# The order of the first loads and of the first k/v projections in a hybrid attention and convolution layer

### What does this kernel compute?

```python
h = rms_norm(x, pre_norm_g[l])
p = h @ w_in[l] + b_in[l]                                 # (B, S, IN_COLS)
q, k, v, g_attn, glu_val, glu_gate, g_conv = jnp.split(p, SPLIT_POINTS, axis=-1)
q = partial_rope(q.reshape(B, S, N_HEADS, HEAD_DIM), cos, sin)
k = partial_rope(k.reshape(B, S, N_KV_HEADS, HEAD_DIM), cos, sin)
...
attn = sliding_window_attention(q, k, v, sinks[l]) * jax.nn.silu(g_attn)
conv = conformer_conv(glu_val, glu_gate, ...) * jax.nn.silu(g_conv)
y = jnp.concatenate([attn, conv], axis=-1) @ w_out[l] + b_out[l]
x = x + rms_norm(y, post_norm_g[l])
```

### What was edited?

The SyncE queue asks for the third x tile (number 2) only when the first half of the k/v weights has landed, and for the fourth (number 3) behind it; the k/v bias goes in front of both. In the list, `KV.0` and `KV.1` now stand in front of the third tile's transposes `B.2`, and the work on k and v that follows from them moves ahead too. No operation is added or left out.

```diff
--- before.py
+++ after.py
@@ -253,12 +253,12 @@
 
 
 SEQ_A = """
-SQ.0 SQ.1 N.0 B.0 N.1 Eb.0 SQ.2 TAB.0 B.1 Ea.0 Ea.1 Eb.1 SIN.0 N.2 B.2 Ea.2 Eb.2 SQ.3 KV.0 N.3 KV.1 KV.2 K1.0 K1.1
-K2.0 B.3 Ea.3 K1.2 QA.0 K2.1 Eb.3 K2.2 QA.1 K3.0 K3.1 K3.2 KT.0 KT.1 KE.0 KT.2 QA.2 KE.1 KE.2 QA.3 KV.3 QB.0
-K1.3 SQ.4 QB.1 QF.0 K2.3 QR.0 QT.0 N.4 QB.2 QF.1 SQ.5 B.4 QR.1 QT.1 QF.2 K3.3 QB.3 Eb.4 Ea.4 N.5 QR.2 QT.2
-KT.3 QA.4 KE.3 SQ.6 QF.3 B.5 QR.3 QT.3 QB.4 Eb.5 Ea.5 N.6 SQ.7 QA.5 QF.4 B.6 QR.4 QT.4 N.7 QB.5 Ea.6 SQ.8 Eb.6
-B.7 QF.5 QA.6 Ea.7 QR.5 QT.5 Eb.7 N.8 QB.6 QF.6 B.8 QR.6 QT.6 QA.7 Ea.8 Eb.8 QB.7 KV.4 QF.7 QR.7 QT.7 KV.5
-K1.4 K2.4 K3.4 KV.6 K1.5 K2.5 KT.4 K3.5 KE.4 KV.7 K1.6 K2.6 KT.5 K1.7 KE.5 KV.8 K3.6 K2.7 K3.7 K1.8
+SQ.0 SQ.1 N.0 B.0 N.1 Eb.0 Ea.0 TAB.0 B.1 KV.0 Ea.1 Eb.1 SIN.0 KV.1 SQ.2 K1.0 K1.1 K2.0 N.2 B.2 Ea.2 Eb.2 SQ.3
+K2.1 K3.0 KT.0 KV.2 N.3 KE.0 B.3 Ea.3 K1.2 QA.0 Eb.3 K2.2 QA.1 K3.1 K3.2 KT.1 KT.2 QA.2 KE.1 KE.2 QA.3 KV.3
+QB.0 K1.3 SQ.4 QB.1 QF.0 K2.3 QR.0 QT.0 N.4 QB.2 QF.1 SQ.5 B.4 QR.1 QT.1 QF.2 K3.3 QB.3 Eb.4 Ea.4 N.5 QR.2
+QT.2 KT.3 QA.4 KE.3 SQ.6 QF.3 B.5 QR.3 QT.3 QB.4 Eb.5 Ea.5 N.6 SQ.7 QA.5 QF.4 B.6 QR.4 QT.4 N.7 QB.5 Ea.6 SQ.8
+Eb.6 B.7 QF.5 QA.6 Ea.7 QR.5 QT.5 Eb.7 N.8 QB.6 QF.6 B.8 QR.6 QT.6 QA.7 Ea.8 Eb.8 QB.7 KV.4 QF.7 QR.7 QT.7
+KV.5 K1.4 K2.4 K3.4 KV.6 K1.5 K2.5 KT.4 K3.5 KE.4 KV.7 K1.6 K2.6 KT.5 K1.7 KE.5 KV.8 K3.6 K2.7 K3.7 K1.8
 """
 SEQ_B = ("KT.6 KE.6 KT.7 KE.7 K2.8 K3.8", "KT.8 KE.8")
 
@@ -714,12 +714,12 @@
                 cx.dma('sp', pos_i.ap, pos_t, s_c2, W=[pos_i], nowait=True)
                 cx.dma('sp', cpa.ap, cpack_d[:, 0:NCA], s_c, W=[cpa], nowait=True)
                 order = [1, 2, 3, 4, 5, 6, 7, 8, 0]
-                for n in (1, 2):
-                    p1_load(0, order[n], n, bufs)
+                p1_load(0, order[1], 1, bufs)
                 cx.dma('sp', bkv.ap, bqkv_d[:, 1024:1280], s_bkv, W=[bkv])
-                p1_load(0, order[3], 3, bufs)
                 for h, sem in ((0, s_kvw), (1, s_kvw2)):
                     cx.dma('pool', kvh[h].ap, wv(w_in, 1024, 256, 8 * h, 8), sem, R=[bufs[0][0]], W=[kvh[h]])
+                p1_load(0, order[2], 2, bufs, R=[kvh[0]])
+                p1_load(0, order[3], 3, bufs)
                 for i in range(4):
                     cx.dma('pool', wq0f[i].ap, wv(w_in, 256 * (i // 2), 256, 8 * (i % 2), 8), s_wq[i], W=[wq0f[i]])
                 p1_load(0, order[4], 4, bufs, R=[wq0f[2]])
```

### Where does the old version spend its time?

How to read it: one execution, slowest core, us unless ns; L and a number is a source line. 1 busy time by engine, 2 the same in 40 slices (tenths; PEclk the granted TensorE clock), 3 DMA queues, 4 the chain that set the end, 5 groups by cost and what they waited for, 6 DMA issues and landing times.

```text
span 1062.2 us, 17338 instructions; the slowest of 8 cores (1047.0 to 1062.2 us)
## 1 busy us (share of the span) xinstructions
PE 1009.4 (95%) x6682; PEld 533.8 (50%) x6682; DVE 544.5 (51%) x921; ACT 409.7 (39%) x1003; POOL 212.9 (20%) x216
## 2 busy tenths in 40 slices
PE   4999999999999999989999999989999699999996
PEld 2785445555555444445445644555555444444443
DVE  5475204577784474266455530256777428433334
ACT  4441126565664370154221222646556335302111
POOL 1180001244454200000000000023544340000000
PEclk9999999999999999999999999999999899999999
DMA  8988545598997999887697343368899966983555
GB/s 216 217 164 143 100 80 84 138 189 172 176 215 175 217 158 169 230 182 172 112 156 134 60 74 69 63 155 170 166 206 171 211 161 123 181 172 52 74 78 114
DMA packets 68403, 156.70 MB, mean 148 GB/s; under 512 B 45681, under 2 KB 46065, under 8 KB 57969
## 3 DMA queue, kind: packets, MB, share of 16 engines
q0 software_dynamic: 8928, 80.74, 46.2%
q1 hardware_dynamic: 59394, 74.85, 27.7%
HBM read 188.99 MB, written 36.83 MB: 213 GB/s over the span
## 4 chain that ended last, share of the span: by engine, by line
PE 66%; DVE 13%; DMA 10%; ACT 7%; issue 3%; SPq 1%; POOL 1%; ACTq 0%; DVEq 0%; POOLq 0%
PE psum L1290 16%; PE psum L1171 10%; PE psum L901 10%; PE psum L668 5%; PE psum L947 5%; PE psum L957 4%; ACT arena L1060 4%; DMA arena<-x_ext 4%; PE psum L1259 3%; DMA arena<-w_out 2%; PE psum L1001 2%; DVE arena L1047 2%; PE psum L664 2%; DVE psum L1039 2%; PE psum L651 1%
## 5 line engine op out<-in xcount | busy, mean ns | idle before, releaser
L1290 PE MATMUL psum<-arena 128*128 128x512 bf16 x960 | 208.8, 379 | 0.0
L1290 PEld LDWEIGHTS psum<-arena 128*128 128x128 bf16 x960 | 93.6, 98 | 111.4
L947 PE MATMUL psum<-arena 128*128 128x352 bf16 (+1 forms) x768 | 124.2, 316 | 0.0
L957 PE MATMUL psum<-arena 128*128 128x352 bf16 (+1 forms) x768 | 120.7, 310 | 0.0
L1060 ACT ACTIVATE arena<-psum,arena 128x128 f32<-128x128 f32 x256 | 94.3, 368 | 53.4 <-DVE arena L1050 33.7
L1171 PE MATMUL psum<-arena 128*128 128x512 bf16 x512 | 111.5, 379 | 0.0
L901 PE MATMUL psum<-arena 128*128 128x512 bf16 x512 | 111.3, 379 | 0.0
L947 PEld LDWEIGHTS psum<-arena 128*128 128x128 bf16 x768 | 73.7, 99 | 43.5 <-issue 7.0
L957 PEld LDWEIGHTS psum<-arena 128*128 128x128 bf16 x768 | 75.2, 98 | 37.8
L1308 ACT ACTIVATE arena<-arena 128x2048 bf16<-128x2048 f32 x15 | 28.7, 1910 | 152.2 <-DVE arena L1293 152.2
L1039 DVE COPY_PREDICATED psum<-arena,psum 128x1024 f32<-128x1024 uint16 x32 | 38.7, 1211 | 88.2 <-PE psum L1033 88.2
(11 more groups left out here) (143 smaller groups left out, 1277.4 us busy)
## 6 DMA issues: line engine op xcount, KB each, us to landing
arena<-w_in POOLq DMA_DIRECT2D x12, 2048.0 KB, 15.7
arena<-x_ext SPq DMA_DIRECT2D x18, 1024.0 KB, 13.3
arena<-w_in POOLq DMA_DIRECT2D x15, 1024.0 KB, 11.7
out<-arena POOLq DMA_DIRECT2D x15, 1024.0 KB, 8.8
arena<-w_out POOLq DMA_DIRECT2D x6, 2048.0 KB, 21.9
scr<-arena SPq DMA_DIRECT2D x16, 264.0 KB, 5.0
arena<-scr SPq DMA_DIRECT2D x16, 264.0 KB, 4.0
arena<-scr SPq DMA_DIRECT2D x16, 263.8 KB, 4.9
```

The source lines that it names most:

```text
L947: cx.op('pe', lambda e, k=k: e.matmul(out=bank[bv][:, 0:n], lhsT=wbuf.ap[:, k, o:o + 128], rhs=xv[:, k, st:st + n], start=(k == 0), stop=( ...
L957: cx.op('pe', lambda e, k=k: e.matmul(out=bank[bg][:, 0:n], lhsT=wbuf.ap[:, k, o + 128:o + 256], rhs=xv[:, k, st:st + n], start=(k == 0), ...
L1290: cx.op('pe', lambda e, k=k: e.matmul(out=bank[b], lhsT=MIX.ap[:, k, j * 128:(j + 1) * 128], rhs=wo[n][k][0].ap[:, wo[n][k][1], :], start= ...
```

### How fast was the old version?

| what | value |
|---|---|
| time, median of 2 runs | 1055.82 us (1055.42 to 1056.21) |
| profiled execution, its own time | 1063.79 us |
| its span, slowest core | 1062.2 us (cores: 1047.0 to 1062.2) |
| TensorE matmul busy, of the span | 1009.4 us (95%) |
| TensorE busy in 0 to 20, 20 to 30, 30 to 40, 40 to 50 us | 9.07, 4.46, 8.45, 10.00 us |
| TensorE busy in 50 to 60, 60 to 70, 70 to 80, 80 to 90 us | 8.54, 9.65, 10.00, 9.23 us |
| share of the 16 DMA engines in 0 to 20, 20 to 30, 30 to 40, 40 to 50 us | 0.83, 1.03, 0.84, 0.99 |
| from issue to landing of the six 512 KB w_in pieces asked for at 9 us | 12.2 to 27.7 us, median 21.8 |

### What happened to the run time?

The edit cost 0.67% of the run time.

The changed kernel takes 1067.02 us (median of 24 runs) against 1060.33 us for the kernel before (median of 23 runs): a ratio of 1.0067, 95% interval 1.005 to 1.0084, some 7 us slower. The median of before lies 4.5 us above the 1055.82 us of its first two runs. The profiled execution of the changed kernel took 1067.76 us, with a span of 1066.2 us on its slowest core, core 0. The eight cores differ by more than 10 us within one execution, so the mean of their spans is given too: it rises from 1051.2 us (runs of the kernel before timed together with the experiments) to 1057.8 us, by 6.6 us, give or take 0.9 (about two standard errors of the difference). Executions in which half of the cores ran at a much lower granted clock (1143.99 and 1148.8 us of the 24, for example) count in the medians but not in the ratios and mean spans.

What follows compares the result with a forecast made beforehand. The prediction took the x tiles' arrival, not TensorE, to bound the kernel here; plus 3.5 us of wait for the fourth tile minus some 0.5 us of k/v work gave plus 3 us, 1058.8 us; predicted 1058.5 us, range 1052.5 to 1064.

Steps and rivals of the forecast that it cites:

- That the change delays the start of the kernel and that the dense work after it passes this on: TensorE, nearly dense from the fourth tile's transposes (37.2 us) to 50 us, passes any delay of them on to the end.
- slack between 50 and 66 us: Stretch where VectorE and GpSimd bind; the fourth tile's delay might be hidden there, leaving 1053.5 us.
- The empty queue, put at some 3 us: After the second tile (14.9 us) the x queue stands empty some 3 us, until the first k/v weight half lands.
- its guess of 16 us for the weights: Estimate that the first half of the k/v weights lands at about 16 us, shortly after the second tile.
- That the weight queue takes the gap, so that its work is not lost: The weight queue uses the x queue's some 3 us gap; later x tiles come at about the old times.
- That the fourth tile's load is what binds: The chain lies on loads until the fourth tile lands (30.8 us); it lands 3 to 4 us later, plus 3.5 us wait.
- That the k/v projections are off the chain, and that moving them saves 0.5 us: First two tiles' projections run perhaps 6 us before 29.0 us, off the chain; some 0.5 us leaves TensorE's dense stretch.
- The strongest case for the other side: Weight queue cannot use the gap, or slack hides the fourth tile's delay; earlier k/v work shows alone: 1053.5 us.

### Why the prediction had the direction right and the size wrong

The forecast was 1058.5 us, 3 us above the first runs of the kernel before; measured were 1067.0 us against 1060.3 us. So 4.5 us of the distance are the kernel before itself, whose later runs were slower than its first two, and the change cost 6.7 us instead of 3.

The main cause: the third x tile is asked for only when the first half of the k/v weights has landed, at about 17.6 us, although the second tile has left the x queue, but for 0.02 MB, by 12 us. The queue stands still for almost 10 us (0.02 MB from 12 to 21.6 us on core 5, before 1.29 MB), and the third tile's squares start at 29.3 instead of 19.5 us in the mean of the cores. With the loads changed alone the kernel was as slow (ratio 1.0073) as with the whole change (1.0067); with the third tile alone asked for at the start again, the ratio fell to 1.0017 and the mean span of the cores by 4.2 us.

**That the change delays the start of the kernel and that the dense work after it passes this on.** Right. The fourth tile's transposes start 6.9 us later in the mean (42.7 for 35.8 us), the first projection of the second q half 6.8 us later, the mean span is 6.6 us longer. No slack between 50 and 66 us absorbed it.

**The empty queue, put at some 3 us.** This is the term that was mis-sized. The prediction counted from the second tile's landing to its guess of 16 us for the weights. But a tile's bytes are through before its landing is seen (second tile: 0.02 MB left to move at 12 us, landed at 13.6 us), the weights landed at 17.6 us, and the third tile's bytes only appear at 21.6 us, 4 us after it was asked for. That makes almost 10 us in place of 3. The fourth tile then lands at about 35.5 us, 6.0 us later than before, as a kernel showed whose fourth tile's squares wait for its load alone; the prediction had 3 to 4 us.

**That the weight queue takes the gap, so that its work is not lost.** Right in the main. The weights took all of the DMA engines' time (shares of 99.9% and 103.6%). From 12 to 21.6 us on core 5 they moved 0.67 MB more than before, and the x queue 1.27 MB less; at the prediction's own prices (3.2 us for a 512 KB piece, 4.1 us for a 1 MB tile) that is 4.1 us of the engines' time brought forward for 5.0 us put off. The time was spent on the weights, which the path did not need yet.

**That the fourth tile's load is what binds.** Wrong for the kernel after: the load bound before, and after the change it no longer does. On the chain after stand the third tile's load, its squares, a table load, its normalisation, its transposes and their copy, and only then the fourth tile's squares, at 37.6 us in the mean, 2.1 us after the fourth tile lands. Some 1.3 us come back, since the table load that used to follow the fourth tile's squares (1.28 us) now follows the third's. By these terms (the landing is taken from the kernel whose squares wait for it): 6.0 + 2.1 - 1.3 = 6.8 us, of the 6.9 us seen. The 6.8 us stand where the prediction's sum had 3.5 us. Relieving the fourth tile's squares of this wait moved its transposes forward by 1.6 us, but the time hardly changed (1.0059): the third tile's k/v projection, late as well, came behind them on TensorE, and both ran at a lower clock.

**That the k/v projections are off the chain, and that moving them saves 0.5 us.** They are off the chain in the changed kernel, but the saving did not come, and bringing them forward has a cost of its own. With the order of work changed alone, and the loads as before, the fourth tile's transposes started 4.1 us later and the mean span grew by 3.6 us (the slowest core's ratio, 1.0014, has an interval from 0.9995 to 1.0034). In that order the third tile's normalisation stands behind the second tile's k/v bias addition, and so behind weights that land at 24.7 us, and behind projections that TensorE did at a slower pace on seven cores (4.34 to 5.28 us for 24 matmuls). On the eighth they took 2.78 us, and with weights that came at the same time its fourth tile's transposes started 2.0 us earlier (37.27 and 39.30 us). In the whole change this cost is hidden: the weights are there earlier (the projections are done by 25.7 us on core 5), the third tile comes later (28.7 us), and of two paths to the same transposes only the longer one counts. That is why 7.0 and 3.6 us together make 6.6 us.

**The strongest case for the other side: the delay is hidden in slack or the gap unused, the earlier k/v work shows alone, 1053.5 us.** It did not come about: nothing hid the delay, and the earlier k/v work by itself is a loss.

**The lower clock of TensorE is not the main cause.** After its idle time the granted clock of the changed kernel falls to 0.50, the lower of its two levels (1.2 and 2.4 GHz); the kernel before shows a fall in its first 100 us on one core alone (core 2, 0.66 from 35 to 40 us). Core 0 of the changed kernel (us; busy time and count of PE, PEld, DVE, ACT and POOL; granted clock, DMA share, GB/s):

```profile
28.00:32.00 4.00, 0.00 (x0) 0.00 (x0) 0.27 (x2) 1.76 (x1) 0.00 (x0) 1.00 1.04 262
...
36.00:42.00 6.00, 4.48 (x30) 3.40 (x31) 2.40 (x6) 3.55 (x6) 0.00 (x0) 0.50 0.80 197
```

But with the loads changed alone the granted clock read 1.00 from 20 to 44 us on all eight cores, and the loss was as large (7.0 us of mean span). In the changed kernel the third tile's k/v projection takes 3.23 us on core 5 at the lower clock, yet the fourth tile's transposes behind it still wait 0.69 us for VectorE, so it ends nothing. Of the third tile's transposes the first eight stand on the chain, with 1.03 us; at the pace of the fourth tile's (16 in 1.05 us) they would take some 0.5 us less, an estimate. The Trainium skill ("TensorE: Matmul & The Clock Gate", Part 1) gives 1.2 GHz as the clock of an idle array and 2.4 GHz as that of a busy one; the granted 0.50 after the idle time agrees. With the loads alone it does not: there core 5 reads 1.00 through 13.19 us of idle time, though the 16 transposes behind it took 1.86 us.

### What carries over to other kernels?

A transfer that was made to wait for another queue's transfer cost more here than the wait: the queue ran dry before the previous landing was seen, and bytes came only microseconds after the new request. So keep one request waiting in every queue whose data is on the chain (here 4 us passed from the request to the first stretch with bytes, and one tile that did not have to wait was worth 4.2 us). To bring the weights in earlier pays only if the work that they release ends on the path; here TensorE did its projections 9 us earlier and then stood still for 9.35 us. And in engines that work strictly in order, work moved forward brings its own waits in front of everything behind it: look at which load each of them needs last.

### What was not expected of the hardware?

- With only the weight loads (f32 read, bf16 written) in flight the DMA engines were full at 172 GB/s as the profile counts; with x tiles beside them, as full, 260 GB/s. The profile counts the bytes written; by the bytes read both are some 340 GB/s (worked out from the queues' rows above), so here a load that halves its data on the way took nearly as much of the engines' time, per byte read, as one that does not.
- From the request of the third tile (17.66 us) to the first stretch in which its queue moves anything (from 21.6 us) pass some 4 us, with the engines full of the other queue's packets. How much of it is the request's own latency was not tried.
- The granted clock does not tell all of TensorE's pace: in the kernel before, 16 transposes took 1.86 us at 27.4 us and 1.05 us at 37.2 us, both in stretches with a granted clock of 1.00. Why was not tried. With the order of work changed alone, this pace made 2.0 us between two cores whose weights came at the same time (24 matmuls in 4.45 and 2.78 us).
